# Four added streams of 512 constant columns per step in the samples' attention

**Trace summary.** One profiled execution on the slowest core, in us unless ns is written; L12 is line 12 of the kernel. 1 busy time (PEld: TensorE's weight loads), 2 busy tenths in 40 slices (PEclk: granted clock), 3 DMA queues, 4 the chain that ended last, 5 costly groups with the idle time before them and its releaser, 6 DMA issues.

```text
span 2108.3 us, 31221 instructions
## 1 busy us (share of the span) xinstructions
PE 1973.1 (94%) x13443; PEld 1766.8 (84%) x13443; DVE 893.3 (42%) x1652; ACT 473.2 (22%) x746; POOL 78.4 (4%) x146
## 2 busy tenths in 40 slices
PE   5989999899999789999999899899987899999998
PEld 3767778768788789999999887688876899999997
DVE  3533332244211256363635422336553663636352
ACT  1512131134322132111111223211111311111111
POOL 1000012300120000000000000000000000000000
PEclk7899999589866789999999999877757999999999
DMA  9566644400131122222222454301112222222211
GB/s 355 192 217 224 217 155 153 145 1 1 52 123 47 41 81 81 81 80 80 90 89 94 131 176 146 119 23 63 63 43 105 81 81 80 80 80 85 94 60 45
DMA packets 160173, 218.72 MB, mean 104 GB/s; under 512 B 7271, under 2 KB 131198, under 8 KB 159630
## 3 DMA queue, kind: packets, MB, share of 16 engines
q1 hardware_dynamic: 148814, 177.52, 25.5%
q0 software_dynamic: 11264, 39.86, 5.5%
HBM read 199.66 MB, written 21.76 MB: 105 GB/s over the span
## 4 chain that ended last, share of the span: by engine, by line
PE 89%; DVE 6%; ACT 2%; DMA 2%; issue 1%; SPq 0%; ACTq 0%; DVEq 0%
PE ps L1320 13%; PE ps L1322 13%; PE ps L1319 13%; PE ps L1030 4%; PE ps L1032 4%; PE ps L1031 4%; PE ps L1218 3%; PE ps L905 2%; PE ps L1434 2%; PE ps L1131 2%; PE ps L1117 2%; PE ps L1285 2%; PE ps L1286 2%; PE ps L1288 2%; PE ps L956 1%; PE ps L1146 1%
## 5 line engine op out<-in xcount | busy, mean ns | idle before, releaser
L1319 PE MATMUL ps<-arena_r,wring_r 128*128 128x288 f32 x2048 | 569.3, 293 | 10.1 <-DVE hbuf_r L2056 10.1
L1322 PE MATMUL ps<-arena_r,wring_r 128*128 128x288 f32 x2048 | 434.9, 293 | 0.0
L1319 PEld LDWEIGHTS ps<-arena_r,wring_r 128*128 128x128 f32 x2048 | 386.3, 189 | 10.3 <-issue 10.3
L1322 PEld LDWEIGHTS ps<-arena_r,wring_r 128*128 128x128 f32 x2048 | 330.0, 189 | 0.0
L1320 PE MATMUL ps<-hbuf_r,wring_r 128*128 128x288 f32 x1024 | 287.6, 297 | 0.0
L1320 PE MATMUL ps<-arena_r,wring_r 128*128 128x288 f32 x1024 | 285.3, 295 | 0.0
L1774 ACT ACTIVATE wring_r<-wring 128x2048 fp32r<-128x2048 f32 x64 | 122.6, 1918 | 617.8 <-DMA wring<-in_mlp_w 617.8
L1320 PEld LDWEIGHTS ps<-hbuf_r,wring_r 128*128 128x128 f32 x1024 | 194.4, 190 | 0.0
L1320 PEld LDWEIGHTS ps<-arena_r,wring_r 128*128 128x128 f32 x1024 | 192.4, 188 | 0.0
L2377 DVE SCALAR_TENSOR_TENSOR xbuf<-ps,mod,xbuf 128x288 f32<-128x288 f32 (+1 forms) x128 | 56.1, 480 | 242.6 <-PE ps L1322 242.6
L1030 PE MATMUL ps<-wring_r,xbuf_r 128*128 128x512 f32 x360 | 149.5, 415 | 0.0
(11 more groups left out here) (373 smaller groups left out, 2941.7 us busy)
## 6 DMA issues: line engine op xcount, KB each, us to landing
wring<-in_mlp_w SPq DMA_DIRECT2D x64, 1024.0 KB, 5.2
arena<-in_ada_w SPq DMA_DIRECT2D x40, 1024.0 KB, 6.1
wring<-in_even_w_in SPq DMA_DIRECT2D x14, 1024.0 KB, 7.8
wring<-in_gla_w_in SPq DMA_DIRECT2D x12, 1024.0 KB, 5.4
wring<-in_ada_w SPq DMA_DIRECT2D x4, 2048.0 KB, 27.7
xbuf<-xspill SPq DMA_DIRECT2D x2, 2304.0 KB, 8.6
arena<-in_cache_cmp_kv POOLq DMA_DIRECT2D x16, 256.0 KB, 10.1
wring<-in_cache_diff_k POOLq DMA_DIRECT2D x16, 256.0 KB, 3.0
```

The source lines that it names most:

```text
L1319: pe.matmul(bank, hi, x_hi[:, k, cols], start=k == 0, stop=False)
L1322: mm = pe.matmul(bank, lo, x_hi[:, k, cols], start=False, stop=k == KC - 1)
```

**Starting point.**

| what | value |
|---|---|
| median of 3 runs | 2114.39 us |
| profiled execution, its own time | 2109.99 us |
| its span in the profile | 2108.3 us |
| TensorE (PE) busy | 1973.1 us, 94% |
| VectorE (DVE) busy | 893.3 us, 42% |
| ScalarE (ACT) busy | 473.2 us, 22% |
| TensorE's share of the chain of work that ended last | 89% |
| mean granted TensorE clock over the span | 0.897 |

**Reference program.**

```python
def diff_attention(q, q_pos, k, v, k_pos, lam):
    ...
        s = jnp.einsum('nqhmd,nkhmd->nhmqk', qi, k) * DK_A ** -0.5
        p = masked_softmax(s, k_pos[None, :] <= pi[:, None])
        a = p[:, :, 0] - lam * p[:, :, 1]
        return jnp.einsum('nhqk,nkhe->nqhe', a.astype(v.dtype), v)

def window_attend(q, q_pos, k, v, k_pos):
    s = jnp.einsum('nqgrd,nkgd->ngrqk', q, k) * DH_B ** -0.5
    ...
    p = masked_softmax(s, mask)
    return jnp.einsum('ngrqk,nkgd->nqgrd', p.astype(v.dtype), v)
```

**Change tried.** A helper multiplies the bf16 identity with 512 constant columns into a whole PSUM bank. It is called four times for a step: in each half of `s_keys`, in `s_scores` and in `s_values`, each time ahead of the products that write this bank. The banks and waits are the ones that these products have anyway; the products that come after start their accumulation anew, and nothing reads what the stream wrote.

```diff
+            def stream(bank):
+
+                pe.matmul(bank, identb, cb[:, 2 * P:2 * P + 512], start=True, stop=True)
+
             def s_keys(v):
...
                     if c >= 3:
                         pe.wait_ge(kt_kept, c - 2)
+                    stream(ps[:, c % 3, :])
                     for w in range(4):
...
                 bank = ps[:, 3 + v % 2, :]
+                stream(bank)
                 pe.matmul(bank[:, PAST:PAST + TS], identb, newmask[:, n, :], start=True, stop=True)
...
                 if v >= 2:
                     pe.wait_ge(so_kept, v - 1)
+                stream(ps[:, 6 + v % 2, :])
                 for s in range(4):
                     for b in range(3):
```

**After the run.** New time over old: 1.0056, so slower.

| | before | after |
|---|---|---|
| median | 2117.51 us (20 runs, 2110.41 to 2125.50) | 2126.74 us (20 runs, 2113.47 to 2143.74) |
| ratio to before | | 1.0056, 95% interval 1.0031 to 1.0081 |
| profiled execution, its own time | 2109.99 us | 2124.02 us |
| its span | 2108.3 us | 2122.3 us |
| mean granted clock over the span | 0.897 | 0.898 |

The change made the kernel slower, by 0.3 to 0.8%. The streams are constant scratch work, so the outputs are the same.

What follows compares the result with a forecast made beforehand. TensorE was taken to bound the stretch of 132.6 us; 96 us plus 15 us of streams at full clock, at a mean clock near 0.78, gave about 135 us. Gain and price about cancel: 2117 us, range 2100 to 2132 us.

Steps and rivals of the forecast that it cites:

- The bound: Samples' steps, 564.5 to 697.1 us: TensorE busy for all 132.6 us, with no wait for DMA, ScalarE or VectorE.
- The price: 64 added streams of 512 columns, all on the path: 0.234 us each at full clock, 15 us in all.
- The clock term: Samples' steps: clock still falls in the values but comes back sooner after; mean near 0.78 instead of 0.66.
- The way to slower: Samples' steps: clock stays at 0.66, all streams paid at it, 23 us, giving 2137 us; chance of slower 0.34.

**Why the prediction came out as it did.**

**The bound held.** The forecast said that TensorE bounds the samples' steps and that nothing hides the streams. The profile after shows no new wait, and the stage grew by 9.1 us, from 143.3 to 152.4 us, close to the 9.2 us between the medians.

**The price was sized a little high.** The forecast took 0.234 us per stream, 15 us in all, from the projections' products of 512 columns. A step at full clock went from 6.35 to 7.07 us: 11.5 us in all. The streams in keys and scores cost 0.20 us each, those in the values 0.10 to 0.12 us. Streams added right behind the first ones, eight per step, cost 0.215 us each. The Trainium skill, TensorE: Matmul & The Clock Gate, section "Wait — 56ns, not 53.3ns?", gives 215.7 ns for 512 columns at 2.4 GHz; the trace agrees, with those 0.215 us. The Trainium skill, TensorE: Matmul & The Clock Gate, section "Step-by-step: what each phase is for" says that the next weights load while a matmul runs; the trace agrees, in that with a stream ahead of value products their weight loads start together with the stream, and that such a stream cost half.

**The clock term is the step that failed.** The forecast expected the clock still to fall in the values and to come back sooner after, with a mean near 0.78, so that gain and price cancel. The fall came; the sooner return did not. In seven steps in a row of the profile after, the clock was low for 6.8 us of 10.2, where before it was mostly low for 6.8 and 3.4 us in turn, and the streams in keys and scores, which were to bring it back, ran at the low clock themselves. Over the stage the mean was 0.71, against 0.67 before. At the forecast's 0.78, with 0.44 of the time low and a loss of 39.3 us per 88 us of low time (0.29 x 2 x 152.4), the stage would have been 113.1 / (1 - 0.44 x 0.445) = 140.6 us instead of 152.4. This term was short by some 12 us; the price, sized 3.5 us too high, hid part of it.

**The number was partly luck.** The forecast said about no change, 2117 us, counted from 2114.39 us, the median of 3 runs; from the median of 20 runs, 2117.51 us, it would have been 2120. The kernel became slower by 0.56%, to 2126.74 us, inside the stated range, because the range was wide for the clock's answer and the errors in price and clock had opposite signs. The way to slower that the forecast named, all streams paid at an unchanged clock of 0.66, was near in its clock, but its 23 us were more than twice the 9.1 us measured.

**Main cause.** The added streams cost 11.5 us on the engine that bounds the stage, and the clock gave back little of it: what the low clock adds to the stage went from 41.7 to 39.3 us in the profiled executions, that is 2.4 us, and by the interval of the ratio at most about 5 us. How much the clock gives back depends on where the streams stand. The clock falls in the values, more than half of a step, and three of the four streams stand in keys and scores. With all four spread over the values the kernel took 2087.73 us, 0.9888 of before (0.9820 to 0.9956), the clock stayed at full for 85.4 us on end, and the low clock added 10.3 us in the fastest execution. With all four in keys and scores it took 2132.56 us, 1.0066 (1.0040 to 1.0091), and the low clock added 48.5 us in the slowest. With three in keys and scores as in the change, but the values' stream moved from their start to their middle, the ratio was 0.9996 (0.9970 to 1.0023), below the change's 1.0031 to 1.0081 with a step of nearly the same length at full clock, 7.05 and 7.07 us.

**What stays open.** Place is not all. With three streams in keys and scores and none in the values the ratio was 0.9991 (0.9958 to 1.0024), and in the fastest execution the clock held for 33.8 us across values without a stream; a fourth stream at the values' start (the change) or in the scores made it worse, although it costs only 1.9 or 3.4 us at full clock. With each of the change's streams issued twice the clock rose to 0.83, but the price of 25.3 us ate the gain (ratio 1.0024, 0.9998 to 1.0050). Place and step length also changed together: at full clock a step takes 6.76 us with all four in the values and 7.17 us with all four outside. The losses above are read from one execution each, and executions of one kernel differ: those of the change ran from 2113 to 2144 us, at span clocks from 0.902 down to 0.891. A kernel can run many steps at full clock and then, with the same instructions, fall into a pattern of one fall of the clock per step, as the run with the moved stream showed (40.8 us at 1.00, then 75 us at 0.66). What brings this pattern on, and whether the length of a step does, was not tried.

**What to carry to other kernels.**

Work that is added to keep TensorE's clock up is best tried first where the clock falls, and must be priced there: look in the trace for the part in which the clock drops, not for the part with room. Split the stage into its steps at full clock and what the low clock adds; the first shows the price of an addition, the second all that it can give back. Among the small value products, which wait for their weights, a stream cost about half of what it cost elsewhere, 0.10 to 0.12 us against 0.20, so here the better place was also the cheaper one. Where executions of one kernel spread by 30 us, as those of the change did, judge by many runs and not by one profile.

**What the runs showed of the hardware that was not expected.**

With the values' stream moved to their middle, TensorE was busy for all of 75.0 us and had the low clock for two thirds of them (0.66): a full busy row does not mean a full clock. The Trainium skill, TensorE: Matmul & The Clock Gate, section "What's actually happening", says that "activity releases the throttle"; if activity is taken to be the profile's busy row, the trace does not agree, with no gap in those 75.0 us. Why the clock falls in the 24 small value products no run here shows; it stayed at full for 85.4 us where constant streams stood among them.

More streams did not mean a higher clock: with three streams in keys and scores the samples' steps ran at 0.80 in the profiled execution, and with four at 0.67. The first is the fastest of its runs and the second the slowest, but over all runs the span's clock was 0.897 to 0.908 with three and 0.891 to 0.900 with four.
